# Gate and convolution sigmoids by tanh, the norm sums moved into the last projection, and the row banks spread between the levels

**Profiler page.** How to read it: one execution, slowest core, us unless ns; L and a number is a source line. 1 busy time by engine, 2 the same in 40 slices (tenths; PEclk the granted TensorE clock), 3 DMA queues, 4 the chain that set the end, 5 groups by cost and what they waited for, 6 DMA issues and landing times.

```text
span 1577.0 us, 20964 instructions
## 1 busy us (share of the span) xinstructions
PE 1367.4 (87%) x6824; PEld 785.9 (50%) x6824; DVE 831.7 (53%) x1747; ACT 327.3 (21%) x896; POOL 246.5 (16%) x356
## 2 busy tenths in 40 slices
PE   7999999999899999999999699578887978878781
PEld 6467576585674765856747565423332322323220
DVE  3585875866858748668587323653232222323225
ACT  2123232222232322222323211101111111111112
POOL 2221111201211112012111100023111111111100
PEclk9999999999999999999999789689899988999896
DMA  9230310211303102103021340469999999999984
GB/s 252 39 96 3 81 41 28 55 40 28 95 2 81 41 28 55 40 28 95 2 54 42 149 145 27 193 233 414 416 420 407 399 414 408 397 393 416 382 354 184
DMA packets 125252, 275.10 MB, mean 174 GB/s; under 512 B 21660, under 2 KB 93526, under 8 KB 100502
## 3 DMA queue, kind: packets, MB, share of 16 engines
q1 hardware_dynamic: 104150, 196.21, 34.9%
q10 hardware_dynamic: 8912, 63.31, 9.8%
q0 software_dynamic: 12160, 15.19, 3.0%
HBM read 272.43 MB, written 27.87 MB: 190 GB/s over the span
## 4 chain that ended last, share of the span: by engine, by line
PE 50%; DVE 20%; DMA 18%; issue 7%; ACT 3%; ACTq 0%; DVEq 0%; POOL 0%; POOLq 0%; SPq 0%
DMA arena<-in_w_up 18%; PE PB L1531 11%; PE PB L1167 7%; DVE arena L1725 5%; PE PB L1161 5%; DVE arena L1697 4%; PE PB L1117 4%; PE PB L1436 4%; PE PB L1245 2%; PE PB L1273 2%; PE PB L1551 2%; PE PB L1138 1%; PE PB L1097 1%; PE PB L1367 1%; PE PB L1328 1%
## 5 line engine op out<-in xcount | busy, mean ns | idle before, releaser
L1531 PE MATMUL PB<-arena 128*64 128x512 f32 x1024 | 263.9, 663 | 83.7 <-DMA arena<-in_w_up 75.1
L1531 PEld LDWEIGHTS PB<-arena 128*64 128x64 f32 x1024 | 76.4, 152 | 244.0 <-issue 147.9
L2074 DVE TENSOR_SCALAR arena<-arena 128x256 f32<-128x256 f32 x32 | 9.4, 294 | 332.0 <-ACT arena L996 331.8
L1161 PE MATMUL PB<-arena 128*128 128x384 f32 x512 | 171.2, 488 | 6.6 <-DVE arena L1698 6.6
L1167 PE MATMUL PB<-arena 128*128 128x128 f32 x1280 | 171.5, 291 | 6.2 <-ACT arena L874 5.5
L1143 PE MATMUL PB<-arena 128*128 128x512 f32 x384 | 169.1, 596 | 0.0
L1167 PEld LDWEIGHTS PB<-arena 128*128 128x128 f32 x1280 | 160.6, 203 | 14.4 <-ACT arena L874 7.4
L935 ACT ACTIVATE arena<-PB 128x512 f32<-128x512 f32 (+3 forms) x116 | 60.0, 521 | 407.2 <-PE PB L1539 215.3
L1161 PEld LDWEIGHTS PB<-arena 128*128 128x128 f32 x512 | 95.4, 190 | 70.9 <-DVE arena L1698 7.7
L1551 PE MATMUL PB<-arena 128*64 128x512 f32 x512 | 116.9, 598 | 10.0 <-issue 6.0
L1143 PEld LDWEIGHTS PB<-arena 128*128 128x128 f32 x384 | 71.6, 190 | 88.0 <-issue 87.5
(11 more groups left out here) (436 smaller groups left out, 1982.3 us busy)
## 6 DMA issues: line engine op xcount, KB each, us to landing
arena<-in_w_gate SPq DMA_DIRECT2D x64, 1024.0 KB, 11.2
arena<-in_w_down SPq DMA_DIRECT2D x64, 1024.0 KB, 17.9
arena<-in_w_up ACTq DMA_DIRECT2D x60, 1024.0 KB, 14.7
arena<-in_w_in SPq DMA_DIRECT2D x58, 512.0 KB, 5.7
Sb<-in_state_dn SPq DMA_DIRECT2D x8, 512.0 KB, 4.1
out<-Sb POOLq DMA_DIRECT2D x8, 512.0 KB, 3.9
arena<-in_w_out SPq DMA_DIRECT2D x1, 4096.0 KB, 12.3
arena<-in_w_up SPq DMA_DIRECT2D x4, 1024.0 KB, 8.9
```

What stands on the lines that cost most here:

```text
L1161: last = mm(gate_bank[(n + 1) % 2][0:R, 0:3 * P], hT[:, c, n * P:n * P + R], wrow[:, c, :, :].rearrange("p g k -> p (g k)"), start=c == 0, ...
L1531: last = mm(gu_bank[a][half[k], :], xT[:, a, c, half[k]], wgu[a][:, k, :, c, :], start=c == 0, stop=c == KC - 1)
```

**Old kernel.**

- time, median of 3 runs: 1575.76 us (1569.48 to 1576.32)
- the profiled execution: its time, its span: 1578.63 us, 1577.0 us
- TensorE matmuls, busy: 1367.4 us, 87% of the span
- VectorE, busy: 831.7 us, 53%
- ScalarE, busy: 327.3 us, 21%
- GpSimd, busy: 246.5 us, 16%
- first norm-sum matmul (L1187) of two heads in a row: 300.75 us and 405.01 us

**Computes.**

```python
def l2norm(x):
    return x * lax.rsqrt(jnp.sum(x * x, axis=-1, keepdims=True) + 1e-6)

def causal_conv(u, buf, w):
    ...
    return jax.nn.silu(out), full[:, L:]

# deltanet_branch
    q = l2norm(q) * DN_DK ** -0.5
    k = l2norm(k)
    beta = jax.nn.sigmoid(db.astype(f32))
    ...
    o, s = gated_delta(q, k, v, beta, g, s0.astype(f32))
    z = dz.astype(f32).reshape(B, L, DN_HEADS, DN_DV)
    o = rmsnorm(o, norm_w) * jax.nn.silu(z)

# hybrid_layer
    mixed = (jax.nn.sigmoid(gate_a.astype(f32)) * o_a + jax.nn.sigmoid(gate_b.astype(f32)) * o_b).astype(x.dtype)
    x = x + mixed @ w_out
    x = x + hier_moe(rmsnorm(x, norm_ffn_w), w_rg, b_rg, w_re, b_re, w_gate, w_up, w_down)
```

**Patch.** Every sigmoid of the loop is computed from tanh(x/2) on ScalarE, with (1 + t) x in one VectorE instruction; the halves that are left over go into other factors (`hbeta` by 0.5, `dnw` by 0.25, 4 EPS under the logarithm, 0.5 at the mixing). Rows 0 is computed in two halves around the q and k products; rows 1 stands behind the first squaring, rows 2 and rows 3 in halves behind the later scores. Rows 0, 2 and 3 use bank 5, rows 1 uses bank 6; all scores use bank 7. The turn of v goes to bank 6 and comes after the turn of the level's first matrix, and the third convolution's product comes after that matrix on VectorE.

```diff
-                    act.activation(sig[0:R, i % 2, :, :], gate_bank[i % 2][0:R, 0:3 * P].rearrange("p (g k) -> p g k", g=3), ACT.Exp, scale=-1.0).then_inc(s_rows_exp, 1)
+                    act.activation(sig[0:R, i % 2, :, :], row_bank[n][0:R, 0:3 * P].rearrange("p (g k) -> p g k", g=3), ACT.Tanh, scale=0.5).then_inc(s_rows_exp, 1)
...
+                def conv_tanh(g):
+                    act.wait_ge(s_conv_done, h * 3 + (g + 1))
+                    act.activation(ex[:, g, :], co[:, g, :], ACT.Tanh, scale=0.5).then_inc(s_exp_co, 1)
...
                 act.activation(ex[:, 0:2, :], co[:, 0:2, :], ACT.Square).then_inc(s_sq_done, 1)
+                act_functions(LN_EXP_SET)
+                act.wait_ge(s_nrm_ps, h + 1)
+                for g in range(2):
+                    ch.inc(act.activation(qk[:, g, 0:TP], PB[g][:, :], ACT.Ln, bias=eps_t[:, 2:3]))
...
+                act.activation(qk[:, 0, :], qk[:, 0, :], ACT.Exp, scale=-0.5, bias=eps_t[:, 1:2]).then_inc(s_rn_done, 1)
+                act_functions(EXP_TANH_SET)
+                conv_tanh(2)
...
+                gate_tanh(4)
+                act_functions(LN_EXP_SET)
                 ptc(3)
...
+                act_functions(EXP_TANH_SET)
             ch.end(H)
...
+                        if g == 3 and c == 4:
+                            pe.wait_ge(s_sq_done, h + 1)
+                            pe.wait_ge(s_raw_done, h * 8 + 6)
+                            for k in range(2):
+                                mm(PB[k][:, :], ones[:, :], ex[:, k, 0:TP], start=True, stop=True)
+                            mm(PB[4][:, 0:64], ones[:, :], ex[:, 0:2, TP:T], start=True, stop=True).then_inc(s_nrm_ps, 1)
...
-                rows(0)
...
+                rows(0, 0, KC // 2)
                 pe.wait_ge(s_qk_done, h + 1)
                 each(0, kT, kT).then_inc(s_kk_ps, 1)
                 each(1, kT, qT).then_inc(s_kq_ps, 1)
...
+                rows(0, KC // 2, KC)
...
                 square(1)
-                pe.wait_ge(s_rows_done, 1 + h * NT + NT)
...
+                rows(1, 0, KC)
+                square(2)
+                grow(1)
                 scores(0)
-                square(2)
...
+                sample_turns()
+                rows(2, 0, KC // 2)
                 square(3)
                 grow(2)
+                sample_pairs()
+                scores(1)
+                rows(2, KC // 2, KC)
+                square(4)
+                grow(3)
+                sample_turn()
+                turn_p(0)
                 scores(2)
+                rows(3, 0, KC // 2)
+                square(5)
+                grow(4)
...
                 scores(3)
+                rows(3, KC // 2, KC)
+                square(6)
+                grow(5)
+                sample_grow()
                 pv(1)
                 turn_p(2)
+                grow(6)
+                sample_w()
                 pv(2)
                 turn_p(3)
                 pv(3)
...
-                        step(ts(s, s, 1.0, None, ALU.add))
-                    step(dve.reciprocal(gates[0:R, n, :, :], s))
-                    tt(gates[0:R, n, 0, :], gates[0:R, n, 0, :], gate_bank[i % 2][0:R, 0:P], ALU.mult).then_inc(s_rows_done, 1)
+                    ts(gates[0:R, n, 1:3, :], sig[0:R, i % 2, 1:3, :], 1.0, None, ALU.add)
+                    stt(gates[0:R, n, 0, :], sig[0:R, i % 2, 0, :], 1.0, row_bank[n][0:R, 0:P], ALU.add, ALU.mult).then_inc(s_rows_done, 1)
...
+                def conv_product(g):
+                    dve.wait_ge(s_exp_co, h * 3 + (g + 1))
+                    stt(co[:, g, :], ex[:, g, :], 1.0, co[:, g, :], ALU.add, ALU.mult).then_inc(s_co_done, 1)
...
-                    dve.wait_ge(s_exp_co, h * 3 + (g + 1))
-                    step(ts(ex[:, g, :], ex[:, g, :], 1.0, None, ALU.add))
-                    step(dve.reciprocal(ex[:, g, :], ex[:, g, :]))
-                    tt(co[:, g, :], co[:, g, :], ex[:, g, :], ALU.mult).then_inc(s_co_done, 1)
+                    if g < 2:
+                        conv_product(g)
```

More of the change, by code:

```diff
@@ L15 @@
 LN_EXP_SET = 6
+EXP_TANH_SET = 0
 class Chain:
@@ L465, in program, with act_functions @@
         gate_rows = (NP, *range(NP))
-        gate_bank = (PB[6], PB[5])
+        row_bank = (PB[5], PB[6], PB[5], PB[5])
+        def act_functions(which):
+            nc.add_instruction(mybir.InstLoadActFuncSet(act_func_set_id=which, name=nc.get_next_instruction_name(), engine=mybir.EngineType.Activation))
         @block.sync
@@ new lines, in _ @@
+                for u in range(2):
+                    act.activation(qz[u * HD:(u + 1) * HD, :, ds(kv), u, ds(hh * L, L)].rearrange("p b a l -> p b (a l)"),
+                                   PB[4][u * HD:(u + 1) * HD, 96:128].rearrange("p (b l) -> p b l", b=B),
+                                   ACT.Copy, scale=HD ** -0.5).then_inc(s_raw_done, 1)
+                act.wait_ge(s_proj_ps, 1 + h * 4 + 2)
+                act.activation(rawP[:, 1, 3:], PB[1][:, :], ACT.Copy).then_inc(s_raw_done, 1)
@@ L853, in _ @@
+                conv_tanh(0)
+                act.wait_ge(s_D_ps, h + 1)
+                act.activation(E, PB[7][:, :].rearrange("p (n k) -> p n k", n=NP), ACT.Exp).then_inc(s_E_exp, 1)
+                conv_tanh(1)
+                act.wait_ge(s_proj_ps, 1 + h * 4 + 3)
+                act.activation(rawP[:, 2, 3:], PB[2][:, :], ACT.Copy).then_inc(s_raw_done, 1)
                 act.wait_ge(s_co_done, h * 3 + 2)
                 act.activation(ex[:, 0:2, :], co[:, 0:2, :], ACT.Square).then_inc(s_sq_done, 1)
-                gate_exp(1)
@@ L860, in _ @@
+                act.activation(Et, PB[7][:, :].rearrange("p (n k) -> p n k", n=NP), ACT.Copy).then_inc(s_Et_done, 1)
+                act.wait_ge(s_Nt_ps, h + 1)
+                act.activation(PT[:, 0, :, :], PB[3][:, :].rearrange("p (n k) -> p n k", n=NP), ACT.Copy).then_inc(s_Nt_done, 1)
                 act.wait_ge(s_ct_ps, h + 1)
@@ L862, in _ @@
                 act.activation(crow[0:27, :, :], PB[4][0:27, 128:512].rearrange("p (g k) -> p g k", g=3), ACT.Copy).then_inc(s_crow_ready, 1)
[L863 to L874, removed]
+                gate_tanh(1)
                 def power(k):
@@ L896, in _ @@
                 power(1)
+                gate_tanh(2)
+                power(2)
                 act.wait_ge(s_smp_ps, h * 11 + 2)
                 act.activation(sS[:, 3, 0:TS], PB[6][0:TS, 0:TS], ACT.Exp).then_inc(s_sE_exp, 1)
-                power(2)
+                power(3)
                 probs(0)
-                power(3)
+                power(4)
                 probs(1)
                 ptc(0)
-                power(4)
+                gate_tanh(3)
+                power(5)
                 probs(2)
                 ptc(1)
-                power(5)
+                power(6)
                 probs(3)
                 ptc(2)
-                power(6)
+                gate_tanh(4)
+                act_functions(LN_EXP_SET)
                 ptc(3)
@@ L1150, in head, with rows @@
                             last.then_inc(s_projs_ps, 1)
-                    done.then_inc(s_proj_ps, 1)
-                def rows(n):
-                    R = rows_of[n]
[L1155 to L1161, removed]
+                        if g == 3 and c == 4:
[4 more added lines that the diff above has]
+                            mm(PB[4][:, 0:64], ones[:, :], ex[:, 0:2, TP:T], start=True, stop=True).then_inc(s_nrm_ps, 1)
+                    done.then_inc(s_proj_ps, 1)
+                    if g == 1:
+                        pe.wait_ge(s_gm_ready, h * 2 + 2)
+                        pe.wait_ge(s_cst_ready, h + 1)
+                        for n in range(NP):
+                            last = mm(PB[7][:, n * P:(n + 1) * P], gm[:, n, :], m_gt[:, :], start=True, stop=True)
+                        last.then_inc(s_D_ps, 1)
+                def rows(n, c0, c1):
+                    R = rows_of[n]
+                    if c0 == 0:
+                        if n == 0:
+                            pe.wait_ge(s_sS_done, 1 + h)
+                        else:
+                            pe.wait_ge(s_rows_done, 1 + h * NT + (n if n < 3 else n + 1))
+                            pe.wait_ge(s_raw_done, h * 8 + 2)
+                            pe.wait_ge(s_kvr_done, h * 3 + 3)
+                    for c in range(c0, c1):
+                        last = mm(row_bank[n][0:R, 0:3 * P], hT[:, c, n * P:n * P + R], wrow[:, c, :, :].rearrange("p g k -> p (g k)"),
                                   start=c == 0, stop=c == KC - 1)
-                    last.then_inc(s_rows_ps, 1)
+                    if c1 == KC:
+                        last.then_inc(s_rows_ps, 1)
                 def each(bank, lhs, rhs, start=True, stop=True):
@@ L1204, in head @@
                 last.then_inc(s_kr_ps, 1)
+                pe.wait_ge(s_Em_ready, h * 2 + 2)
+                for n in range(NP):
+                    last = tr(PB[7][:, n * P:(n + 1) * P], E[:, n, :], ident[:, :])
```

(96 more changed lines are left out.)

121 lines of the change are left out of this document (42 added, 79 removed).

**Forecast.** TensorE's own work, only reordered, was taken to set each head of about 104.3 us. Stands and clock worth 47 us, less 13 us for new waits, gave a 34 us gain: 1576 - 34 = 1542 us, between 1524 and 1567.

**Effect.** Faster: a run takes 0.91% less time than it did.

The changed kernel takes 1559.73 us (1557.91 to 1564.91, seven runs) against 1575.76 us (1569.48 to 1581.46): the ratio is 0.9909, 95% interval 0.9884 to 0.9934. It is faster by about 16 us, not by the 34 us that were forecast. The profiled execution took 1558.43 us; its span is 1556.8 us, 20.2 us under the span before.

The account below looks back on a forecast made before the run.

Parts of the forecast that it names:

- The reciprocals do not come off as such: In a head, neither 102.0 us of gate reciprocals nor 85.3 us of convolution reciprocals on VectorE shorten the time directly.
- The stands and the clock behind them: In each head, TensorE's waits and the clock fall after one of them cost 5.9 us, 47 us in all.
- The four stands in the front: TensorE's waits before norm sums 0.8 us, a bank of rows 0.9, the first squaring 0.7, the sample's turns 1.5.
- The 1.7 us of clock: Behind the 1.5 us wait before the sample's turns, the granted clock falls, costing about 1.7 us a head.
- The 0.3 us before a probability product: TensorE's wait of 0.3 us before a probability product, counted in the 5.9 us a head to be gained.
- New waits, and the tail that loses its filler: Banks waiting for the previous gate, and the tail without filler: 1.6 us a head allowed, 13 us in all.
- The way to slower: Four set loads a head stop ScalarE; two 3 us stands, each plus 1.7 us clock: 1604 us; chance of slower 0.07.

**Why the prediction was wrong.**

The main cause of the measured outcome: the change saved 5.9 us a head in front of the attention's fourth scores and lost 3.3 us a head behind them, most of it because TensorE's granted clock falls to 0.50 there in every head, for longer than before. The stretch from the products with the sample's state to the sums of that state takes 18.6 us in the changed kernel and 16.6 us before, although a growth (a product that adds to the inverse) of 1.1 us had been moved out of it; its mean granted clock went from 0.94 to 0.77. Eight times 5.9 - 3.3 is 20.8 us, the difference of the two profiled spans being 20.2 us; the medians differ by 16.0, the profiled execution of the kernel before being 2.9 us over its median.

- **The reciprocals do not come off as such.** Right. VectorE lost 188 us of busy time, the kernel 16 us.
- **The stands and the clock behind them are worth 5.9 us a head, 47 us in all.** The front did get shorter by 5.9 us, but that the two agree is in part luck. The four stands in the front, 3.9 us, went, and one of 0.5 us came: a bank of rows that waits for the gate product of the one before. The 1.7 us of clock had been read in one head and taken for all eight; in the kernel before the clock fell in the front of five of the first seven heads, which took 74.1 to 74.5 us there against 73.1 in the other two, so it was worth about 1.0 us in the mean. The 0.3 us before a probability product lies behind the front and grew to 0.7. These come to 4.4 us; which part of the front gave the other 1.5 us was not resolved. Most of the 5.9 us comes without the new order: with the arithmetic changed and TensorE's order untouched the front is 3.9 us shorter, since the stands that waited for a gate product, and the fall of the clock in the front, go with the reciprocals. Moving the norm sums and spreading the rows brought the other 2.0 us; with them went the stands before the norm sums and the first squaring, 0.8 and 0.7 us.
- **New waits, and the tail that loses its filler, cost 1.6 us a head, 13 us in all.** This is the step that failed. The allowance covered the waits as such: 0.5 us in the front, which the 5.9 us already contain, and 0.6 us behind the fourth scores (0.4 us more before a probability product, 0.4 us new before the copied sample rows, 0.2 us less at two others). But the tail was sized by its waits alone, and the clock there was put at nothing. The loss behind the fourth scores was 3.3 us a head, of which the remaining 2.7 us, by subtraction, are matmuls that run at half the clock: eight records of 128 columns took 2.08 us there, and sixteen 1.95 us before the fall. The mean clocks allow it: they mean about 6.8 us a head more at the lower level than before, which costs 3.4 us at most. So a head gained 5.9 - 3.3 = 2.6 us where 5.9 - 1.6 = 4.3 were forecast. The prediction had counted the clock where it was to be gained, and in its case for slower, but not in the tail.
- **The way to slower: set loads that stop TensorE twice, each with a fall of the clock.** No load is seen to stop TensorE. Each takes 1.28 us on ScalarE, four a head, but with the one in the tail moved to where ScalarE stands idle the kernel took 1559.3 us, and the wait before the probability product did not change; with the arithmetic alone, four loads included, the stands before the norm sums and the first squaring stayed at 0.8 and 0.7 us. The fall of the clock in that sentence is what came, without a stop of its kind.

What makes the clock fall there was tested from two sides. With the half bank of rows that the change had put in front of the sixth squaring moved to the products and turns in front of the state products, and the last growth behind the state products, the kernel took 1532.8 us, 27 us less than the changed one with the same matmuls, and 0.9718 of the time before; of the 2.7 us that a head gained about 1.0 are waits that went with it, and the clock in that last stretch rose from 0.77 to 0.87 in the mean. With the arithmetic changed but TensorE's order left alone it took 1546.2 us, 0.9793 of the time before, with a clock of 0.93 there: so the new order made the kernel slower than the arithmetic alone. Both have a dense group of matmuls that ends within 1.5 us of the state products; in the changed kernel the last dense group ends 6.0 us before them, and only one growth of 1.1 us comes after it. This fits the thinner tail as the cause, but does not prove it: the kernel before has its dense group there too, and still its clock dipped behind it in four heads of seven.

Single stands alone do not explain it. With the growth alone put back behind the state products, the 0.4 us stand there went, though one of 0.4 us came in front of the third probability product; the clock still fell, and the time stayed at 1563.9 us. And with the half bank moved the clock fell in the second head for as long as in the changed kernel, some 18 us after the last stand of TensorE. Idle matmuls worth 1.9 us a head at the full clock, put behind the state products, cost nothing, most of all since the clock came back sooner: 1558.0 us against 1559.7.

The Trainium skill, in "TensorE: Matmul & The Clock Gate", section "HAM oscillation — how this bites in real kernels", puts such falls down to gaps in which the array waits for data. Here no gap in the tail was over 0.7 us, so this trace does not bear that out for this fall. The Trainium skill's section behind it, "A second HAM failure mode: psum-queue depth-cycling", says that short idles between groups of matmuls can make the clock swing as well. That comes nearer; but the fall 18 us after the last stand goes beyond what it says.

What stays open is what exactly tips the clock. With the half bank moved it holds in two of the first seven heads, dips in three and falls for as long as in the changed kernel in two, with the same instructions in each. If it held in all, a head would take 97.4 us instead of 99.3, by estimate another 13 to 15 us; an order that does this was not tried.

**What to carry to other kernels.**

When TensorE is the engine that sets the time, dense matmuls used as filler are taken from somewhere: look at what is left at the place that they come from, and read the granted clock of that stretch beside its waits. Price a stretch whose dense matmuls leave it at the lower clock too, and not by its stands alone. Read a fall of the clock in every turn of a loop before multiplying it: here it came in the front of five heads of seven. Where a change has two halves, an arithmetic one and an order, time them apart: here one brought 2.1% and the two together 0.9%.

**What was not expected of the hardware.**

- The granted clock fell to 0.50 in stretches in which TensorE was busy for 3.00 of 3.00 us, with the last stand, of 0.5 us, some 18 us before (the second head of the kernel with the half bank of rows moved). Here a full busy share in the profile did not mean the full clock.
- Heads with the same instructions were granted different clocks: with the arithmetic alone changed, the stretch from the sample's state products to the state sums took 15.9 us in three heads of seven and 17.0 to 18.8 us in four.
- Added work can be free: 15 us of extra matmuls (1.9 us a head at the full clock) left the time where it was (1558.0 against 1559.7 us).
- A function-set load takes 1.28 us, and the next activation starts right behind it. The timeline of ScalarE in the changed kernel:

```profile
285.32 0.74 ACT L869 ACTIVATE arena<-arena,eps_t 128x544 f32<-128x544 f32 x1
286.08 1.28 ACT L470 ACT_TABLE_LOAD   x1
287.37 0.66 ACT L844 ACTIVATE arena<-arena 128x544 f32<-128x544 f32 x1
```

The Trainium skill, in "ScalarE: Activation LUTs", section "What ACT_TABLE_LOAD costs", gives 1283 ns for the load, which this trace shows to the nanosecond, and about 1380 ns more for a drain. This trace shows no drain: 0.02 us lie between the activation before and the load, and the one after begins as it ends.
